# Output norm of the own rows split in prompt and sample part, norms by pairs of feature tiles, table loads called ahead, last copies shared by two engines

## The chip, the cores and the metric

The kernel runs as one program on the 8 cores of a Trainium2 chip. The cores do not exchange anything: each computes all that its own rows need. The time is that of the slowest core, in device microseconds (us); a lower time is better. One core has a matrix engine (TensorE, PE in the profile), a vector engine (VectorE, DVE), a scalar engine for activation functions (ScalarE, ACT), a general engine (GpSimd, POOL), and a sync engine (SyncE, SP) that here only issues transfers. Matmul results go to 8 accumulation banks, called `banks`.

## The reference, cut to what matters

Two layers over 1024 prompt rows and 4 sample rows for each core. Layer 0 is a recurrent mixer with an MLP. Layer 1 is differential attention with an MLP. Only the end of layer 1 is touched by the change:

```python
def diff_attn_mixer(h, lam, attend, W):
    q, k, v = jnp.split(h @ W['diff_w_qkv'], 3, axis=-1)
    ...
    o = attend(q, k, v, lam)
    o = (o * lax.rsqrt(jnp.mean(o * o, axis=-1, keepdims=True) + RMS_EPS)
         * W['diff_subln'].astype(F32) * (1.0 - LAMBDA_INIT))
    ...
# in trunk, for layer 1
    x = x + g_m * (y @ W['w_out'][layer])
    h = rmsnorm(x, W['norm_mlp'][layer]) * (1.0 + sc_f) + sh_f
    x = x + g_f * (jnp.square(jax.nn.relu(h @ W['w_up'][layer])) @ W['w_down'][layer])
return rmsnorm(x, W['norm_f']), ...
```

For the sample rows `attend` reads 16 cached pages of 128 keys and values, and the 4 new ones.

## The kernel before, in words

Every core runs layer 0 and the keys and values of layer 1 for all 1024 prompt rows. From the queries of layer 1 on it works only on its own rows: `OWN` = 128 prompt rows and `NS` = 4 sample rows, `TO` = 132 together. Their activations lie transposed: 128 features on the partitions, 8 feature tiles (`KT`), 132 columns in each. So a whole activation is 128x1056 elements, and a pair of feature tiles is 128x264. `m.xo` is the residual stream of these rows (tensor `x_own` in the profile), `m.oo` the attention output, `m.ho` the normed input of a product (both in `work`), `m.sqo` the squares and scratch, `m.ro` the reciprocal root, `m.mo` the hidden part of the MLP (all in `mix_buffer`).

The end of the program, in order:

1. **Sample attention.** PE turns the 16 key pages and scores them, ACT takes one exponential over 2048 columns, PE turns the probabilities (34 matmuls of 32 columns), DVE copies them (`pts_copied`), PE multiplies them with 16 value pages (272 small matmuls, `tensor_sample_attention`), DVE copies the result, PE turns it, and DVE puts it as 4 columns for each tile beside the prompt rows' attention output, which has been ready since before the sample attention (`oT_done`).
2. **Output norm.** ACT squares all of `m.oo`. PE sums over the partitions with a matrix of 1/1024 (three matmuls of 352 columns). ACT takes Ln and then Exp with factor -0.5, that is the reciprocal root, and each of the two needs its own function table, loaded by an ACT_TABLE_LOAD that the build puts in front. DVE multiplies (`o_normed`).
3. **w_out.** `own_items`: 4 weight items of 1 MB, each two halves of 128 output features by 8 feature tiles, 132 columns. An fp32 matmul shows as two records in the trace, so an item is 32 records and a group of four is 128. DVE adds each item's pair to `m.xo` (`own_residual`).
4. **Norm before the MLP.** ACT squares `m.xo` once all pairs are in, PE sums (`own_sums`, 8 matmuls, 16 records), ACT Ln and Exp, DVE three passes over 128x1056 (`own_norm`).
5. **MLP.** Four times: 4 items of w_up, ACT relu and DVE square by pairs, then 4 items of w_down. The first item of w_down waits for the squares of all four pairs (`own_hidden`).
6. **Final norm and output.** As 4, with two DVE passes, then PE turns the 8 tiles of prompt rows and the 8 of sample rows, ACT copies both out of the banks, and GpSimd issues the two transfers to `y_prompt` (512 KB) and `y_sample` (16 KB).

The weights come through a ring of four slots of 1 MB, `weight_ring`. SP issues the transfer of item n once item n-4 has been used by PE (`weights_used`), and for the w_out items also once the value pages that lay in the slot have been used. PE waits for `weights_in` of each item. All order is written out by hand for each engine in `tensor_program`, `vector_program`, `scalar_program`, `sync_program` and `gpsimd_program`; each engine runs its list in order, and `wait_ge(*when(step))` holds it until another engine has reached the step.

Of the kernel before, what the change touches and what calls it, by code (L numbers as in the profile page):

```python
# [165 lines left out]
def weight_stream(w):  # L166
# [22 lines left out]
    for kind, n in pair_order():  # L189
# [34 lines left out]
              "pts_copied os_ready os_copied os_turned os_done o_sq o_std o_normed",  # L224
# [458 lines left out]
def sync_program(nc, block, led, m, a, o):  # L683
# [3 lines left out]
    def _(sp):  # L687
# [33 lines left out]
        weights(AT_GLU + 4, N_ITEMS)  # L721


def gpsimd_program(nc, block, led, m, a, o):
# [3 lines left out]
    def _(pool):  # L728
# [141 lines left out]
        pool.wait_ge(*when("y_rows"))  # L870
        dma(o["y_prompt"][0], m.yout[:, 0, :], ("out",))
# [9 lines left out]
def tensor_program(nc, block, led, m):  # L881
# [4 lines left out]
    def _(pe):  # L886
# [343 lines left out]
        def own_items(n0, items, src, ready):  # L1230

            for n in range(n0, n0 + items):
# [66 lines left out]
        sq = m.sqo.rearrange("p k t -> p (k t)")  # L1299
        for c in range(3):  # L1300
            last = mm(banks[:, 4 + c, 0:KT * TO // 3], m.mean1[:, :], sq[:, c * KT * TO // 3:(c + 1) * KT * TO // 3])
        last.then_inc(*sig("pe", ("o_summed",)))
        own_items(AT_OUT[1], 4, m.oo, ("o_normed",))
        own_sums("mlp")
        for q in range(4):
            own_items(AT_MLP[1] + 8 * q, 4, m.ho, ("own_h", "mlp"))
            own_items(AT_MLP[1] + 8 * q + 4, 4, m.mo, ("own_hidden", q))
        own_sums("final")
        pe.wait_ge(*when("own_h", "final"))
        for h in range(KT):  # L1310
            tr(banks[:, h // 4, (h % 4) * P:(h % 4) * P + P], m.ho[:, h, 0:OWN])
# [379 lines left out]
def tensor_sample_attention(pe, led, m, mm, tr):  # L1691
# [27 lines left out]
    for b in range(NB):  # L1719
# [49 lines left out]
def vector_program(nc, block, led, m):  # L1769
# [5 lines left out]
    def _(ve):  # L1775
# [318 lines left out]
        vector_sample_attention(nc, led, m, V_)  # L2094
        ts(m.st[:, 0, 0:1], vec("diff_subln"), 1.0 - LAM0, ALU.mult)
        ve.wait_ge(*when("mod_biased", N_ADA - 1))
        for dst, src in ((m.g_m, m.modT[:, 1, G_M:G_M + 8, :]), (m.g_f, m.modT[:, 1, G_F:G_F + 8, :]),
# [1183 lines left out]
```

## Time and profile before

| what | us |
|---|---|
| median of 3 runs (lowest, highest) | 2527.48 (2525.02, 2539.22) |
| the profiled execution: its time | 2545.02 |
| its span on core 1, the slowest | 2543.3 |
| spans of cores 0 to 3 | 2526.8, 2543.3, 2542.5, 2536.5 |
| spans of cores 4 to 7 | 2525.0, 2509.8, 2502.7, 2511.7 |
| start of the w_out items, core 1 | 2359.36 |
| start of the w_up items, core 1 | 2387.77 |
| end of the last w_down item, core 1 | 2517.03 |

The part from the first sample value matmul (2338.25 on core 1) to the end takes the last 205 us of the span, 8% of it. It is a chain: in it usually one engine works and the others wait for it, except that weight transfers run beside the matmuls. Times in the timeline are start and duration, both in us from the start of the core's span; a number in brackets is the idle time of the engine before the row and what ended it. The page's share of busy time is an average over the whole program and tells nothing of this stretch.

### The profile page before, as it was taken

To read this page: it belongs to the slowest core of one execution; us is meant where nothing else is said; L and a number is where in the kernel's file an instruction comes from. 1 tells how busy PE (TensorE), PEld (TensorE's weight loads), DVE (VectorE), ACT (ScalarE), POOL (GpSimd) and SP (SyncE) were. 2 spreads that over 40 slices of the span, in tenths; PEclk is the share of its full clock that TensorE was granted. 3 is DMA by queue.
4 is the path that set the end of the run, shared out by engine and by line. 5 is a ranking of instruction groups with operands and counts; after the bars stand their busy time and mean duration, and the time that the engine had idled before them with its cause. 6 is when DMAs were issued, how large, how long until landed. Compare 5 with 4: busy or idle time off the path is not lost.

```text
span 2543.3 us, 45605 instructions; the slowest of 8 cores (2502.7 to 2543.3 us)
## 1 busy us (share of the span) xinstructions
PE 2208.6 (87%) x19645; PEld 1897.5 (75%) x19645; DVE 1166.7 (46%) x2196; ACT 714.1 (28%) x1282; POOL 71.9 (3%) x131
## 2 busy tenths in 40 slices
PE   3798998888889976698899999999998899767786
PEld 2455665656667865488899999999998898645786
DVE  3225554556655875223554454544546600262311
ACT  3434442434433222222511111112112511141101
POOL 1000000000001100000000000000000000102000
PEclk8799998989888989787899999999999999897898
DMA  7310210303332200041011111121111101315684
GB/s 228 109 41 18 76 35 18 110 19 118 101 103 50 89 32 1 17 133 41 27 50 50 34 50 50 34 67 34 50 51 34 34 17 35 115 67 199 187 250 136
DMA packets 150284, 185.10 MB, mean 73 GB/s; under 512 B 4410, under 2 KB 138961, under 8 KB 149828
## 3 DMA queue, kind: packets, MB, share of 16 engines
q1 hardware_dynamic: 142568, 161.54, 21.1%
q0 software_dynamic: 6624, 20.00, 2.5%
q8 instruction: 156, 2.56, 0.4%
q10 hardware_dynamic: 892, 0.65, 0.1%
q14 instruction: 44, 0.36, 0.0%
HBM read 176.02 MB, written 6.14 MB: 72 GB/s over the span
## 4 chain that ended last, share of the span: by engine, by line
PE 74%; DVE 12%; ACT 7%; issue 3%; DMA 3%; ACTq 1%; another core or an unknown queue 0%; SPq 0%; DVEq 0%; POOL 0%; POOLq 0%
PE banks L888 71%; PE banks L892 3%; DVE x_buffer L1789 3%; DVE work L1783 2%; DVE mix_buffer L1783 2%; DVE w_lo L1783 1%; ACT work L2665 1%; DMA weight_ring<-in_w_up 1%; ACT L2665 1%; DMA weight_ring<-in_diff_w_qkv 1%; DVE work L1789 1%; ACT x_buffer L2665 1%; ACT h_buffer L2665 1%; ACT work L2668 1%; DMA weight_ring<-in_w_ada 1%
## 5 line engine op out<-in xcount | busy, mean ns | idle before, releaser
L1789 DVE SCALAR_TENSOR_TENSOR x_buffer<-banks,modT,x_buffer 128x684 f32<-128x684 f32 (+2 forms) x408 | 234.5, 575 | 145.9 <-PE banks L888 134.3
L888 PE MATMUL banks<-h_hi,w_hi 128*128 128x342 f32 (+1 forms) x1152 | 251.7, 328 | 20.2 <-DVE h_lo L1783 19.6
L888 PE MATMUL banks<-h_lo,w_hi 128*128 128x342 f32 (+1 forms) x1152 | 251.1, 328 | 0.0
L888 PE MATMUL banks<-h_hi,w_lo 128*128 128x342 f32 (+1 forms) x1152 | 250.9, 327 | 0.0
L888 PE MATMUL banks<-h_buffer,weight_ring 128*128 128x342 f32 (+1 forms) x672 | 230.9, 478 | 14.0 <-ACT h_buffer L2665 7.4
L888 PE MATMUL banks<-work 64*64 64x64 f32 (+5 forms) x3584 | 197.8, 263 | 38.7 <-ACT x_buffer L2665 7.9
L1783 DVE TENSOR_TENSOR work<-work 128x64 f32<-128x64 f32 (+6 forms) x184 | 103.5, 563 | 258.7 <-ACT work L2665 253.5
L888 PEld LDWEIGHTS banks<-h_hi,w_hi 128*128 128x128 f32 x1152 | 200.6, 196 | 22.8 <-issue 22.8
L888 PEld LDWEIGHTS banks<-work 64*64 64x64 f32 (+4 forms) x3584 | 142.5, 138 | 91.1 <-issue 35.3
L888 PEld LDWEIGHTS banks<-h_hi,w_lo 128*128 128x128 f32 x1152 | 201.1, 196 | 0.0
L888 PEld LDWEIGHTS banks<-h_lo,w_hi 128*128 128x128 f32 x1152 | 200.7, 197 | 0.0
L888 PEld LDWEIGHTS banks<-h_buffer,weight_ring 128*128 128x128 f32 x672 | 122.8, 195 | 77.0 <-issue 26.8
L888 PE MATMUL banks<-hidden_hi,w_hi 128*128 128x342 f32 (+1 forms) x768 | 164.6, 322 | 6.9 <-DVE x_buffer L1789 6.9
L2668 ACT CAST w_hi<-weight_ring 128x2048 fp32r<-128x2048 f32 x44 | 83.9, 1908 | 298.6 <-PE banks L888 267.4
L2665 ACT ACTIVATE work<-banks 128x684 f32<-128x684 f32 (+5 forms) x118 | 59.6, 505 | 382.7 <-PE banks L888 379.7
L1783 DVE TENSOR_TENSOR w_lo<-weight_ring,w_hi 128x2048 fp32r<-128x2048 f32 x44 | 100.9, 2292 | 139.9 <-ACT w_hi L2668 139.4
L888 PE MATMUL banks<-hidden_lo,w_hi 128*128 128x342 f32 (+1 forms) x768 | 163.5, 321 | 0.0
L888 PE MATMUL banks<-hidden_hi,w_lo 128*128 128x342 f32 (+1 forms) x768 | 162.8, 320 | 0.0
L2668 ACT COPY work<-banks 128x128 f32<-128x128 f32 (+8 forms) x224 | 76.0, 339 | 250.1 <-PE banks L888 163.0
L888 PEld LDWEIGHTS banks<-hidden_hi,w_hi 128*128 128x128 f32 x768 | 128.2, 189 | 11.5 <-DVE x_buffer L1789 11.4
L888 PEld LDWEIGHTS banks<-hidden_hi,w_lo 128*128 128x128 f32 x768 | 130.3, 189 | 0.0
L888 PEld LDWEIGHTS banks<-hidden_lo,w_hi 128*128 128x128 f32 x768 | 129.5, 188 | 0.0
(296 smaller groups left out, 3302.8 us busy)
## 6 DMA issues: line engine op xcount, KB each, us to landing
weight_ring<-in_w_ada SPq DMA_DIRECT2D x48, 1024.0 KB, 6.1
weight_ring<-in_w_up SPq DMA_DIRECT2D x32, 1024.0 KB, 7.5
weight_ring<-in_w_down SPq DMA_DIRECT2D x32, 1024.0 KB, 6.3
weight_ring<-in_diff_w_qkv SPq DMA_DIRECT2D x12, 1024.0 KB, 7.0
weight_ring<-in_w_out SPq DMA_DIRECT2D x8, 1024.0 KB, 9.2
weight_ring<-in_w_in_ab SPq DMA_DIRECT2D x12, 512.0 KB, 6.1
x_spill<-x_buffer SPq DMA_DIRECT2D x1, 4112.0 KB, 24.7
x_buffer<-x_spill SPq DMA_DIRECT2D x1, 4112.0 KB, 17.9
```

The lines of the kernel that those rows point to most:

```text
L888: return nc.tensor.matmul(out, lhsT, rhs, start=start, stop=stop)
L892: return nc.tensor.transpose(out, in_, m.ident[0:k, 0:k])
L1783: do(v.tensor_tensor(out, x, y, op), *steps)
L1789: do(v.scalar_tensor_tensor(out=out, in0=x, scalar=s, in1=y, op0=o1, op1=o2), *steps)
L2665: do(nc.scalar.activation(out, x, f, bias=bias, scale=scale, **kw), *steps)
L2668: do(nc.scalar.copy(out, x), *steps)
```

## The change

Nothing that is computed changes. The edits:

- **Output norm in two parts.** The prompt rows' squares are taken right after the sample attention's exponential, and PE sums them (two matmuls of 512 columns, into banks 0 and 1) between `pts_copied` and the first value page. ACT takes Ln and Exp over 128x1024, and DVE scales, all beside PE's value matmuls. DVE's copies of gates and gains (`beside_values`) move there too. After the sample attention only 4 columns for each tile (128x32) are squared, summed, and scaled.
- **Norms by pairs.** Squares, sums, the multiplications of `own_norm`, and the matmuls that use them go by pairs of feature tiles (`own_x`, `own_squares`, `own_h`, `own_hidden` now have a pair number). The gain is multiplied in `own_residual`, before the reciprocal root is known. The first item of a group after a norm or after the hidden squares waits for pair after pair within its first half.
- **Table loads ahead.** `ready_for_log` is an Ln of one column right after an Exp, which brings Ln's table in before the next norm.
- **Last copies.** ACT copies columns 0 to 511 of the prompt rows' output. DVE copies columns 512 to 1023 and the sample rows. SP issues the transfer of `y_prompt`, GpSimd that of `y_sample`.

The core of the diff:

```diff
@@ sync_program
         weights(AT_GLU + 4, N_ITEMS)
+        for half in range(2):
+            sp.wait_ge(*when("y_rows", half))
+        sp.dma_start(o["y_prompt"][0], m.yout[:, 0, :]).then_inc(*sig("dma_out", ("y_out",), by=16))
+        sp.wait_ge(*when("y_out"))
@@ gpsimd_program
-        pool.wait_ge(*when("y_rows"))
-        dma(o["y_prompt"][0], m.yout[:, 0, :], ("out",))
+        pool.wait_ge(*when("y_rows", 1))
         dma(o["y_sample"][0], m.yout[0:NS, 1, :], ("out",))
@@ tensor_program, own_items
-                if n == n0:
+                if n == n0 and not by_pair:
                     pe.wait_ge(*when(*ready))
...
                     for k in range(KT):
+                        if by_pair and n == n0 and not half and k % 2 == 0:
+                            pe.wait_ge(*when(*ready, k // 2))
@@ tensor_program, own_sums
-            pe.wait_ge(*when("own_squares", step))
             for k in range(KT):
+                if k % 2 == 0:
+                    pe.wait_ge(*when("own_squares", step, k // 2))
@@ tensor_program, after the sample attention
-        for c in range(3):
-            last = mm(banks[:, 4 + c, 0:KT * TO // 3], m.mean1[:, :], sq[:, c * KT * TO // 3:(c + 1) * KT * TO // 3])
-        last.then_inc(*sig("pe", ("o_summed",)))
+        mm(banks[:, 3, 0:KT * NS], m.mean1[:, :], m.sqo[:, :, OWN:TO]).then_inc(*sig("pe", ("o_summed",)))
...
+            own_items(AT_MLP[1] + 8 * q, 4, m.ho, ("own_h", "mlp", 3) if q else ("own_h", "mlp"), q == 0)
+            own_items(AT_MLP[1] + 8 * q + 4, 4, m.mo, ("own_hidden", q), True)
@@ tensor_sample_attention
         pe.wait_ge(*when("pts_copied", b))
+        pe.wait_ge(*when("o_sq_own"))
+        for c in range(2):
+            last = mm(banks[:, c, :], m.mean1[:, :], m.sqo[:, 4 * c:4 * c + 4, 0:OWN])
+        last.then_inc(*sig("pe", ("o_summed_own",)))
@@ vector_program
+        def beside_values():
+            ts(m.st[:, 0, 0:1], vec("diff_subln"), 1.0 - LAM0, ALU.mult)
...
+            ve.wait_ge(*when("o_std_own"))
+            stt(m.oo[:, :, 0:OWN], m.oo[:, :, 0:OWN], m.st[:, 0, 0:1], m.ro[:, :, 0:OWN], ALU.mult, ALU.mult)
...
-                tt(m.xo[:, ks, :], m.xo[:, ks, :], m.sqo[:, ks, :], ALU.add, *([("own_x", step)] if k == 3 else []))
+                tt(m.xo[:, ks, :], m.xo[:, ks, :], m.sqo[:, ks, :], ALU.add, ("own_x", step, k))
+                if step in ("mlp", "final"):
+                    tt(m.ho[:, ks, :], m.xo[:, ks, :], m.gn[:, ks, :] if step == "mlp" else rep(norm_f[:, ks], TO), ALU.mult)
...
-            tt(m.ho, m.xo, mid(rstd, KT), ALU.mult)
...
+            for k in range(4):
+                ks = slice(2 * k, 2 * k + 2)
+                if step == "final":
+                    tt(m.ho[:, ks, :], m.ho[:, ks, :], mid(m.ro[:, 0, :], 2), ALU.mult, ("own_h", step, k))
+                    continue
+                tt(m.ho[:, ks, :], m.ho[:, ks, :], mid(m.ro[:, 0, :], 2), ALU.mult)
+                tt(m.ho[:, ks, :], m.ho[:, ks, :], m.sf[:, ks, :], ALU.add, ("own_h", step, k))
...
+        ve.wait_ge(*when("y_turned_rows"))
+        cp(m.yout[:, 0, 512:D], banks[:, 1, :])
+        cp(m.yout[0:NS, 1, :], banks[0:NS, 2:4, :].rearrange("p b c -> p (b c)"), ("y_rows", 1))
@@ scalar_program
+        def ready_for_log():
+            act(m.lam[:, 7:8], m.eps[:, 2:3], ACT.Ln)
...
+        act(m.sqo[:, :, 0:OWN], m.oo[:, :, 0:OWN], ACT.Square, ("o_sq_own",))
+        ac.wait_ge(*when("o_summed_own"))
+        act(own, banks[:, 0:2, :].rearrange("p b (k q) -> p (b k) q", q=OWN), ACT.Ln, scale=float(D // P), bias=m.eps[:, 0:1])
+        act(own, own, ACT.Exp, ("o_std_own",), scale=-0.5)
+        ready_for_log()
...
-            act(m.sqo, m.xo, ACT.Square, ("own_squares", step))
+            for k in range(4):
+                ks = slice(2 * k, 2 * k + 2)
+                ac.wait_ge(*when("own_x", step, k))
+                act(m.sqo[:, ks, :], m.xo[:, ks, :], ACT.Square, ("own_squares", step, k))
...
-        cp(m.yout[:, 0, :], banks[:, 0:2, :].rearrange("p b c -> p (b c)"))
-        cp(m.yout[0:NS, 1, :], banks[0:NS, 2:4, :].rearrange("p b c -> p (b c)"), ("y_rows",))
+        cp(m.yout[:, 0, 0:512], banks[:, 0, :], ("y_rows", 0))
```

How the order moves, at three places. ScalarE, from the sample attention's exponential to the norm before the MLP, as it stood before:

```order
L2665 ACTIVATE mix_buffer<-work 128x1056 [waits vector_sample,scalar_sample]
L2665 ACT_TABLE_LOAD [waits pe_o_summed]
L2665 ACTIVATE mix_buffer<-banks,eps 128x1056 [waits scalar_sample]
L2665 ACT_TABLE_LOAD
L2665 ACTIVATE mix_buffer<-mix_buffer 128x1056 [waits scalar_start]
```

And now, where the rows of 128x8x128 are the prompt rows' part, those of 128x8x4 the sample rows' part, and `lam<-eps` is `ready_for_log`:

```order
L2686 ACTIVATE mix_buffer<-work 128x8x128 [waits scalar_sample]
L2686 ACT_TABLE_LOAD [waits pe_sample]
L2686 ACTIVATE mix_buffer<-banks,eps 128x8x128 [waits scalar_sample]
L2686 ACT_TABLE_LOAD
L2686 ACTIVATE mix_buffer<-mix_buffer 128x8x128 [waits scalar_start]
L2686 ACT_TABLE_LOAD
L2686 ACTIVATE lam<-eps 128x1 [waits scalar_sample]
L2686 ACTIVATE mix_buffer<-work 128x8x4 [waits vector_sample,scalar_start]
L2686 ACTIVATE mix_buffer<-banks,eps 128x8x4 [waits pe_o_summed,scalar_sample]
L2686 ACT_TABLE_LOAD
L2686 ACTIVATE mix_buffer<-mix_buffer 128x8x4 [waits scalar_start]
L2686 ACT_TABLE_LOAD
```

Behind the wait for the sample sums there is one table load in place of two, and the last one stands behind the Exp.

TensorE, the sums of the norm before the MLP and the first w_up item, now (before, the sums had one wait for all 8, and the item one wait for all of `own_h`):

```order
L892 MATMUL banks<-mix_buffer,mean 128x132 [waits scalar_own]
L892 MATMUL banks<-mix_buffer,mean 128x132
...
L892 MATMUL banks<-work,weight_ring 128x132 [waits vector_own,slot0_weights_in]
L892 MATMUL banks<-work,weight_ring 128x132
L892 MATMUL banks<-work,weight_ring 128x132 [waits vector_own]
L892 MATMUL banks<-work,weight_ring 128x132
L892 MATMUL banks<-work,weight_ring 128x132 [waits vector_own]
L892 MATMUL banks<-work,weight_ring 128x132
L892 MATMUL banks<-work,weight_ring 128x132 [waits vector_own]
L892 MATMUL banks<-work,weight_ring 128x132 x9
```

Within the first item PE waits four times, each time for one pair; the pattern with `mix_buffer` in place of `work` stands at the first item of each w_down group.

VectorE, the norm before the MLP, before:

```order
L1783 TENSOR_TENSOR work<-x_own,mix_buffer 128x1056 [waits scalar_own,vector_own]
L1783 TENSOR_TENSOR work<-work,mix_buffer 128x1056 [waits vector_start] x2
```

and now, behind the wait for ScalarE's Exp:

```order
L1792 TENSOR_TENSOR work<-work,mix_buffer 128x264 [waits scalar_own,vector_start]
L1792 TENSOR_TENSOR work<-work,mix_buffer 128x264 [waits vector_start]
L1792 TENSOR_TENSOR work<-work,mix_buffer 128x264 [waits vector_own]
L1792 TENSOR_TENSOR work<-work,mix_buffer 128x264 [waits vector_start]
```

Three long passes became eight short ones, two for each pair, of which the first four rows stand here; the multiplication by the gain moved into the residual loop.

## Rows read from the trace of the kernel before

**Rows 1.** The page's first part: busy us, share of the span, instructions.
```profile
PE 2208.6 (87%) x19645; PEld 1897.5 (75%) x19645; DVE 1166.7 (46%) x2196; ACT 714.1 (28%) x1282; POOL 71.9 (3%) x131
```

**Rows 2.** The chain that ended last, core 1: start, us, what.
```profile
2338.25 10.10 PE banks L888 x272
...
2349.75 1.09 ACT mix_buffer L2665
...
2350.88 2.04 PE banks L888 x6
2352.93 6.43 issue
...
2380.36 7.41 issue
...
2436.76 1.12 issue
...
2472.22 29.04 PE banks L888 x256
...
2502.38 14.65 PE banks L888 x128
```

**Rows 3.** Timeline, core 1, output norm: start, us, engine, line, operation.
```profile
2353.01 1.28 ACT L2665 ACT_TABLE_LOAD   x1 [2.18 <-PE banks L888]
2354.30 1.14 ACT L2665 ACTIVATE mix_buffer<-banks,eps 128x1056 f32<-128x1056 f32 x1
...
2357.94 1.32 DVE L1789 SCALAR_TENSOR_TENSOR work<-work,mix_buffer 128x1056 f32<-128x1056 f32 x1 [4.32 <-ACT mix_buffer L2665]
```

**Rows 4.** Timeline, core 1: norm before the MLP, and first relu.
```profile
2376.16 0.43 DVE L1783 TENSOR_TENSOR mix_buffer<-banks,mix_buffer 128x264 f32<-128x264 f32 x1 [2.70 <-PE banks L888]
...
2378.29 2.07 PE L888 MATMUL banks<-mix_buffer,mean 128*128 128x132 f32 x16 [2.24 <-ACT mix_buffer L2665]
...
2381.74 0.37 ACT L2665 ACTIVATE mix_buffer<-banks,eps 128x132 f32<-128x132 f32 x1
...
2383.42 0.31 ACT L2665 ACTIVATE mix_buffer<-mix_buffer 128x132 f32<-128x132 f32 x1
2383.83 1.26 DVE L1783 TENSOR_TENSOR work<-x_own,mix_buffer 128x1056 f32<-128x1056 f32 x1 [6.77 <-ACT mix_buffer L2665]
...
2393.22 0.39 ACT L2665 ACTIVATE mix_buffer<-banks 128x264 f32<-128x264 f32 x1 [9.50 <-PE banks L888]
```

**Rows 5.** Timeline, core 1: a 512-column copy; final turns, copies and first output transfer.
```profile
2323.53 0.69 DVE L1792 COPY work<-banks 128x512 f32<-128x512 f32 x1 [6.35 <-remote]
...
2527.98 3.34 PE L892 MATMUL banks<-ident,work 128*128 128x128 f32 x16 [6.08 <-DVE work L1783]
2531.41 2.04 ACT L2668 COPY h_buffer<-banks 128x1024 f32<-128x1024 f32 x2 [6.14 <-PE banks L892]
2533.74 0.57 POOL L740 DMA_DIRECT2D out_y_prompt<-h_buffer  x1 [134.57 <-ACT h_buffer L2668]
```

**Rows 6.** Windows of 1 us, core 1: busy engines, granted clock, DMA share, GB/s.
```profile
2339.00:2340.00 1.00, 1.00 (x28) 0.67 (x20) 0.00 (x0) 0.00 (x0) 0.00 (x0) 0.50 0.00 0
...
2343.00:2344.00 1.00, 1.00 (x44) 0.84 (x40) 0.00 (x0) 0.00 (x0) 0.00 (x0) 0.95 0.06 16
```

**Rows 7.** Timeline of TensorE on core 2: output sums, w_up group.
```profile
2351.52 3.89 PE L888 MATMUL banks<-mix_buffer,mean 128*128 128x352 f32 x6 [1.53 <-ACT mix_buffer L2665]
...
2392.74 17.50 PE L888 MATMUL banks<-work,weight_ring 128*128 128x132 f32 x128 [7.42 <-issue]
```

**Rows 8.** Timeline of TensorE on core 3: last w_up item of a group.
```profile
2458.12 6.42 PE L888 MATMUL banks<-work,weight_ring 128*128 128x132 f32 x32 [5.82 <-DMA weight_ring<-in_w_up]
```

**Rows 9.** Windows of 20 us in the MLP, core 1 and then core 3.
```profile
2480.00:2500.00 20.00, 20.00 (x180) 20.00 (x180) 3.66 (x9) 1.17 (x3) 0.00 (x0) 1.00 0.98 298
...
2440.00:2460.00 20.00, 14.18 (x118) 13.98 (x117) 2.17 (x5) 1.17 (x3) 0.00 (x0) 0.91 0.83 227
```

**Rows 10.** Weight transfers of core 1 from 2340 us on, issue to landing.
```profile
DMA to landing us min/median/max: 5.1/8.4/13.1
```

More of the change, by code:

```diff
@@ L1228, in _, with own_items @@
         n_own = [0]
-        def own_items(n0, items, src, ready):
+        def own_items(n0, items, src, ready, by_pair=False):
             for n in range(n0, n0 + items):
@@ L1305, in _ @@
         for q in range(4):
-            own_items(AT_MLP[1] + 8 * q, 4, m.ho, ("own_h", "mlp"))
-            own_items(AT_MLP[1] + 8 * q + 4, 4, m.mo, ("own_hidden", q))
+            own_items(AT_MLP[1] + 8 * q, 4, m.ho, ("own_h", "mlp", 3) if q else ("own_h", "mlp"), q == 0)
+            own_items(AT_MLP[1] + 8 * q + 4, 4, m.mo, ("own_hidden", q), True)
         own_sums("final")
-        pe.wait_ge(*when("own_h", "final"))
         for h in range(KT):
+            if h % 2 == 0:
+                pe.wait_ge(*when("own_h", "final", h // 2))
             tr(banks[:, h // 4, (h % 4) * P:(h % 4) * P + P], m.ho[:, h, 0:OWN])
@@ L2093, in _ @@
                 stt(P0, P1, st[:, 8:9], P0, ALU.mult, ALU.add, ("probs", s - 1))
[L2094 to L2097, printed above, removed]
-                         (m.gn, m.gain[:, 1, 1, :, :]), (m.sf, m.modT[:, 1, SH_F:SH_F + 8, :])):
-            cp(dst[:, :, 0:OWN], rep(src[:, :, 0], OWN))
-            cp(dst[:, :, OWN:TO], rep(src[:, :, 1], NS))
+        def beside_values():
+            ts(m.st[:, 0, 0:1], vec("diff_subln"), 1.0 - LAM0, ALU.mult)
+            ve.wait_ge(*when("mod_biased", N_ADA - 1))
+            for dst, src in ((m.g_m, m.modT[:, 1, G_M:G_M + 8, :]), (m.g_f, m.modT[:, 1, G_F:G_F + 8, :]),
+                             (m.gn, m.gain[:, 1, 1, :, :]), (m.sf, m.modT[:, 1, SH_F:SH_F + 8, :])):
+                cp(dst[:, :, 0:OWN], rep(src[:, :, 0], OWN))
+                cp(dst[:, :, OWN:TO], rep(src[:, :, 1], NS))
+            ve.wait_ge(*when("o_std_own"))
+            stt(m.oo[:, :, 0:OWN], m.oo[:, :, 0:OWN], m.st[:, 0, 0:1], m.ro[:, :, 0:OWN], ALU.mult, ALU.mult)
+        vector_sample_attention(nc, led, m, V_, beside_values)
         ve.wait_ge(*when("o_std"))
-        stt(m.oo, m.oo, m.st[:, 0, 0:1], m.ro, ALU.mult, ALU.mult, ("o_normed",))
+        stt(m.oo[:, :, OWN:TO], m.oo[:, :, OWN:TO], m.st[:, 0, 0:1], m.ro[:, :, OWN:TO], ALU.mult, ALU.mult, ("o_normed",))
         n_own = [4]
+        norm_f = m.vecT[:, VEC["norm_f"][0]:VEC["norm_f"][0] + 8]
         def own_residual(gate, step):
@@ L3098, in _ @@
         scalar_sample_attention(nc, ac, led, m, act, cp)
+        def ready_for_log():
+            act(m.lam[:, 7:8], m.eps[:, 2:3], ACT.Ln)
+        own, ends = m.ro[:, :, 0:OWN], m.ro[:, :, OWN:TO]
+        act(m.sqo[:, :, 0:OWN], m.oo[:, :, 0:OWN], ACT.Square, ("o_sq_own",))
[3 more added lines that the diff above has]
+        ready_for_log()
         ac.wait_ge(*when("oT_done"))
-        act(m.sqo, m.oo, ACT.Square, ("o_sq",))
+        act(m.sqo[:, :, OWN:TO], m.oo[:, :, OWN:TO], ACT.Square, ("o_sq",))
         ac.wait_ge(*when("o_summed"))
-        ro = m.ro.rearrange("p k t -> p (k t)").rearrange("p (c t) -> p c t", c=3)
-        act(ro, banks[:, 4:7, 0:KT * TO // 3], ACT.Ln, scale=float(D // P), bias=m.eps[:, 0:1])
-        act(ro, ro, ACT.Exp, ("o_std",), scale=-0.5)
+        act(ends, banks[:, 3, 0:KT * NS].rearrange("p (k q) -> p k q", q=NS), ACT.Ln, scale=float(D // P), bias=m.eps[:, 0:1])
+        act(ends, ends, ACT.Exp, ("o_std",), scale=-0.5)
+        ready_for_log()
         def own_std(step):
-            ac.wait_ge(*when("own_x", step))
-            act(m.sqo, m.xo, ACT.Square, ("own_squares", step))
+            for k in range(4):
+                ks = slice(2 * k, 2 * k + 2)
+                ac.wait_ge(*when("own_x", step, k))
+                act(m.sqo[:, ks, :], m.xo[:, ks, :], ACT.Square, ("own_squares", step, k))
             ac.wait_ge(*when("own_summed", step))
@@ L3114, in _ @@
         own_std("mlp")
+        ready_for_log()
         i = 8
```

16 lines of the change are left out of this document (5 added, 11 removed).

## The prediction

> **What bounds the kernel now.** The page says that TensorE is busy for 87% of the span of 2543.3 us [rows 1], but that is an average over a long program, and the change touches only its last 205 us. So I went to the chain that ended last and read it in order of time from the sample values on [rows 2]. What the reader is to see there: in this stretch nothing runs twice over. TensorE works, then stands still while ScalarE and VectorE do a norm, then works again. Four kinds of holes show: 6.43 us before the w_out items, 7.41 us before the w_up items, 1.12 us before each of the four w_down groups (one stands in the rows), and the last norm with the output. The timelines then say what fills each hole [rows 3 to 5]. Beside it runs the weight stream, one 1.05 MB item for each of TensorE's. Two w_down/w_up groups in a row take 29.04 us for 8 items [rows 2], so 3.63 us an item or 0.1134 us a record, and that asks for 289 GB/s. A full window shows 298 GB/s [rows 9], so the stream keeps up, narrowly. TensorE's own chain ends last except where an item lands late.
>
> **Output norm.** Before, the value matmuls end at 2338.25 + 10.10 = 2348.35, and w_out starts at 2352.93 + 6.43 = 2359.36 [rows 2]: 11.01 us. Copies and turns up to the Square, which starts at 2349.75 [rows 2], take 1.40 of them and stay. The other 9.61: Square 1.08, sums 2.04, then 6.43 of two table loads at 1.28, a Ln of 1.14, an Exp of about 1.1 and a multiplication of 1.32 [rows 3], and hand-offs of 0.4 in all. After it, the same steps run over 32 columns. A ScalarE pass over 132 columns takes 0.31 to 0.37, over 264 it takes 0.39 [rows 4], so about 0.25 for 32; a VectorE pass over 264 takes 0.43 and over 1056 it takes 1.26 [rows 4], so 0.19 for 32; the one sum matmul 0.1. With one table load: 0.25 + 0.1 + 0.28 + 1.28 + 0.25 + 0.19 + 0.4 = 2.75. Gain 6.9.
>
> Against it stand two matmuls of 512 columns that are put ahead of the values. Three of 352 took 2.04 at the full clock [rows 2] and 3.89 at the half one on core 2 [rows 7]; by columns, 1024 cost 1.98 or 3.77. The granted clock is at the half level (1.2 GHz) when the values start and reaches the full one (2.4 GHz) only at about 2343 [rows 6]. So they run slow and cost 3.8. But those 3.8 us would pass before the values, which then meet the full clock that much sooner: of the 4.8 slow microseconds that the values had, 1 is left, and the other 3.8 hold work for 1.9. Net cost 1.9, between 0.1 (if the sums bring the clock up at once) and 3.8 (if the clock comes up as late after the values' start as now). I take 1.9, since the clock rose after a stretch of work and the sums are work too. ScalarE's Ln, three table loads and Exp (6.3 us by rows 3) and VectorE's copies and multiplication lie beside the 8 to 10 us of values, with 1 to 2 us to spare; if that cover were short, the os copy on VectorE would wait for it by as much. **Output norm together: 5.0 less.**
>
> **Norm before the MLP.** Before, from the end of w_out (2359.36 + 16.71 = 2376.07) to 2380.36 + 7.41 = 2387.77 [rows 2]: 11.70. After, from the same point: two VectorE passes on the last pair, 0.1 + 0.43 + 0.03 + 0.43 = 0.99 [rows 4]; its Square 0.09 + 0.39, so 1.47. The sums of the three earlier pairs run meanwhile, 12 of 16 records of 0.129 [rows 4], until 1.55; the last four, until 2.1. Ln without its load, 0.09 + 0.37, 2.56; one table load, 3.86; Exp, 4.19; two passes on the first pair, 0.1 + 0.89, and the start of TensorE at 5.24. Gain 6.5. Then TensorE eats a pair in 4 records, 0.45, while VectorE needs 0.92 for the next: three times 0.46 of stutter, 1.4, if the clock is up. It was not before: the w_up group on core 2 took 17.50 [rows 7] where 14.52 is the full-clock time. If the shorter hole (3.1 us in place of 7.4) leaves the clock at the full level, the stutter costs 1.4 and up to 3.0 of slow time goes; if it falls, a pair takes 0.9 and there is no stutter. Both come to about the same. **6.5 less**, between 5.1 and 8.1.
>
> **Table loads.** One of the two loads goes from each of three norms, and it is contained in the sums here; the rows say 1.28 each, the Ln starting 0.01 after its load ends [rows 3]. The Trainium skill, page "ScalarE: Activation LUTs", section "What ACT_TABLE_LOAD costs", counts a drain of about 1380 ns on top of the load, 2.66 us for a switch. By that three loads would be worth 8.0 in place of 3.9, and the forecast would be 4.1 lower. The rows show no such drain, neither before nor behind the load, so I go by them.
>
> **Hidden part.** The first w_down item waits 1.12 for relu and square of the last pair [rows 2], four times. Now it runs the first three pairs meanwhile, 12 records of 0.1134, 1.36, which is longer than the 1.12. So the whole hole closes: 4.5 at most. What comes late next is the stream: with the holes TensorE asks for 8 items in 30.2 us, 278 GB/s, and without them for 289. The landing took 8.4 us in the middle and 13.1 at most [rows 10], and three items of cover are 10.9. Core 3 already waited 5.82 for one item [rows 8] in a window that carried only 227 GB/s [rows 9]. I take 1.0 of the 4.5 as given back. **3.5 less**, between 0 and 4.5.
>
> The Trainium skill, page "HBM Reference", section "Specifications (TRN2)", gives some 358 GB/s as effective for a core. By it an item needs 2.9 us against TensorE's 3.63, no item would ever be late and the whole 4.5 would stay. The windows between 227 and 298 speak for less.
>
> **Final norm and output.** Before, the last w_down item ends at 2517.03: 2472.22 + 29.04, a hole of 1.12 and four more items of 14.65 together [rows 2]. The turns end at 2527.98 + 3.34 = 2531.32 [rows 5]: 14.3. After: as above up to Exp at 4.19; one VectorE pass for each pair, the first at 4.72, the last at 6.1; then the last two prompt turns, 0.4, and the eight sample turns, half of 3.34; 8.3 in all. Gain 6.0. The copies: ScalarE's two took 2.04; VectorE now has 0.69 for 512 columns [rows 5] and some 1.26 for four partitions of 1024 (the pass over 1056 in rows 4), 1.98, while ScalarE is done sooner. Gain 0.1. The output: GpSimd's start 0.29 after the copies' end and its issue of 0.57 [rows 5] for y_prompt give way to SP's. For SP's transfer of 512 KB the trace has only loads of 1 MB that landed in 5.1 at best [rows 10], so between 0.6 less and 1.4 more; both queues end in the same stretch, and I take 0. **6.1 less.**
>
> **Costs at nothing.** The extra VectorE pass in each residual lies in the 2.7 us in which VectorE waits for TensorE's next item [rows 4]. The last `ready_for_log` lies in the w_up group. VectorE's V rows (8 passes after the norm) end some 3 us before TensorE needs the last hidden pair; without that cover the first w_down item would wait.
>
> **The sum.** 5.0 + 6.5 + 3.5 + 6.1 = 21.1. The profiled execution took 2545.0 and would take 2523.9. It was 17.5 over the median of the runs, but the stretch has the same shape on all cores, so I take the same amount from the median: 2527.5 - 21.1 = 2506.4, said as 2507.
>
> **Rivals.** (1) The stream becomes the bound on the slowest core. For it: the demand rises to 289 against 298 at best, and stalls of 2 to 6 us exist already. Against: they are few. Then the 3.5 goes and some 4 of the norm's gain is waited for again: 21.1 - 7.5 = 13.6, 2514. (2) The clock keeps its full level over the shorter holes and comes up early in the values: 3 + 2 + 1 more at the three places, 2501. For: the 1.12 holes never lowered it. Against: core 2 was at the half level after a hole of 1.53 [rows 7]. (3) The moved work is not covered: the clock comes up late, the sums cost 3.8, and VectorE holds the os copy for 2: 4 less gain, 2511. (4) Slower than before: the stream falls so far that it takes all gains back. 28 items of 1.05 MB follow the four already in the ring; TensorE needs 101.6 for them. To lose 21.1 they must take 122.7, that is a rate under 239 GB/s for the whole MLP, in place of 270 to 298 with one window of 227. It would come from the eight cores asking more at the same time; at 230 GB/s it would be 2532. (5) The change does not do what it says: the Relus or Squares bring another table in, so that Ln's load comes back. The order shows no load there; it would give 3.9 back, 2511.
>
> **How the numbers follow.** Chances: the forecast, 2502 to 2511, 0.60; rival 1, 0.17; rival 2, 0.08; rivals 3 and 5, 0.10; rival 4, 0.02; something unseen, 0.03. What a measurement of this kernel can tell from no change is about 0.5%, 12.6 us; faster by more than that is below 2514.8. This takes in the forecast, rival 2, rivals 3 and 5 and most of rival 1: 0.87; within 0.5%: 0.10; slower: 0.03. The range reaches from 2498 (rival 2 with the spread of runs) to 2518 (rival 1 with it).
>
> **What would show it.** Right: in the new timeline the hole before w_out near 2.3 us, from sums to w_up near 3.1, no hole before w_down, one table load for each norm between sums and Exp, turns that end some 8.3 after the last w_down item, and no wait of TensorE for weights above 6 in all. The value stage should be longer by 1.9 with its sums. Wrong: waits for `weight_ring` in every group, VectorE late at the os copy, two loads in a norm, or a tail behind the copies that has grown.

## The result, and the profile after

The changed kernel takes 0.9923 of the time before, with a 95% interval of 0.9901 to 0.9944: of 2534.4 us, the median of before in the same runs, that is 19.5 us less (14 to 25). Its own median is 2512.5 us, against 2507 forecast and a range of 2498 to 2518. The profiled execution that came with the result was a disturbed one with a low clock, so all rows of after are from a second profile of the same kernel (`after_again`). Its slowest core is core 3, with a span of 2494.2 us.

The two profiles differ by 38.5 us in the mean span of their cores, but 16.4 of that lies ahead of the changed stretch, where nothing was changed; there one execution differs from another. So I compare stretches, each as the mean of the eight cores, read from TensorE's timeline of each core. The stretch begins where the 34 matmuls that turn the probabilities end; before, that is 1.06 ahead of the values.

| stretch, mean of 8 cores, us | before | after | difference | forecast |
|---|---|---|---|---|
| probabilities turned to start of w_out | 22.00 | 17.64 | -4.4 | -5.0 |
| w_out, 4 items | 16.63 | 16.96 | +0.3 | 0 |
| end of w_out to start of w_up | 11.92 | 5.54 | -6.4 | -6.5 |
| MLP, 32 items | 125.69 | 120.36 | -5.3 | -3.5 |
| of it waits for `weight_ring` | 1.59 | 1.69 | +0.1 | +1.0 |
| last w_down item to end of the turns | 14.26 | 8.68 | -5.6 | -6.0 |
| end of the turns to end of the span | 11.96 | 11.23 | -0.7 | -0.1 |
| all | 202.46 | 180.41 | -22.1 | -21.1 |

One line of this table is worth less than its decimals say: the MLP varies between executions of the same code by what the weight stream costs it. Three profiles of kernels with the old waits (this one, `split_only` and `before_sp` below) have 125.69, 123.32 and 124.20 there, 124.4 in the mean; four of the changed MLP (`after_again`, `no_ahead`, `early_sums`, `pool_waits`) have 119.9. By these the MLP lost 4.5.

TensorE's timeline of core 3 after the change (start, us, engine, line, operation, idle time before and what ended it), from the probabilities to the final turns; line 892 answers to 888 before, 896 to 892:

```profile
2305.09 7.23 PE L892 MATMUL banks<-work 128*128 128x32 f32 x34 [4.77 <-DVE work L1795]
2313.39 3.78 PE L892 MATMUL banks<-mix_buffer,mean 128*128 128x512 f32 x4 [1.06 <-DVE work L1801]
...
2325.09 0.62 PE L892 MATMUL banks<-work 4*4 4x128 f32 x16
2326.32 0.44 PE L896 MATMUL banks<-ident,work 128*128 128x128 f32 x2 [0.61 <-DVE work L1801]
2327.43 0.41 PE L892 MATMUL banks<-mix_buffer,mean 128*128 128x32 f32 x2 [0.67 <-ACT mix_buffer L2686]
2330.22 16.97 PE L892 MATMUL banks<-work,weight_ring 128*128 128x132 f32 x128 [2.38 <-issue]
2347.03 1.51 PE L892 MATMUL banks<-mix_buffer,mean 128*128 128x132 f32 x12
2348.77 0.72 PE L892 MATMUL banks<-mix_buffer,mean 128*128 128x132 f32 x4 [0.23 <-ACT mix_buffer L2686]
2352.74 17.70 PE L892 MATMUL banks<-work,weight_ring 128*128 128x132 f32 x128 [3.25 <-DVE work L1792]
2370.27 14.56 PE L892 MATMUL banks<-mix_buffer,weight_ring 128*128 128x132 f32 x128
...
2389.47 11.07 PE L892 MATMUL banks<-work,weight_ring 128*128 128x132 f32 x96 [1.03 <-DMA weight_ring<-in_w_up]
...
2430.79 14.56 PE L892 MATMUL banks<-mix_buffer,weight_ring 128*128 128x132 f32 x128
2445.19 14.56 PE L892 MATMUL banks<-work,weight_ring 128*128 128x132 f32 x128
2459.59 14.56 PE L892 MATMUL banks<-mix_buffer,weight_ring 128*128 128x132 f32 x128
...
2475.73 0.72 PE L892 MATMUL banks<-mix_buffer,mean 128*128 128x132 f32 x4 [0.22 <-ACT mix_buffer L2686]
2479.13 3.80 PE L896 MATMUL banks<-ident,work 128*128 128x128 f32 x16 [2.69 <-DVE work L1792]
```

What to see, against [rows 2]: the hole of 6.43 before w_out is 2.38, the hole of 7.41 before w_up is 3.25, and the w_down group that starts at 2370.27 has no bracket, so its hole of 1.12 is gone. From the start of one w_down group to the start of the next it was 30.16 (2472.22 to 2502.38 in [rows 2]) and is 28.80 (2430.79 to 2459.59), so a closed hole gives 1.36. That is the 1.12 of its bracket and 0.24 more: the two groups between holes made a row of 29.04, where two groups without a hole start 28.80 apart. In exchange there is a new row of 3.78, the two matmuls of 512 columns in front of the values. And both first groups still take 16.97 and 17.70 where a full-clock group takes 14.56. The windows of 1 us of the same core say why (busy time of PE, PEld, DVE, ACT, POOL, then granted clock, DMA share, GB/s):

```profile
2317.00:2318.00 1.00, 1.00 (x21) 0.65 (x24) 0.27 (x2) 0.75 (x1) 0.00 (x0) 0.53 0.00 0
2318.00:2319.00 1.00, 1.00 (x44) 0.88 (x40) 0.00 (x0) 0.99 (x2) 0.00 (x0) 1.00 0.00 0
...
2328.00:2329.00 1.00, 0.00 (x0) 0.00 (x0) 0.00 (x0) 0.98 (x2) 0.00 (x0) 0.59 1.11 386
...
2334.00:2335.00 1.00, 1.00 (x7) 1.00 (x6) 0.00 (x0) 0.00 (x0) 0.00 (x0) 0.50 0.27 94
2335.00:2336.00 1.00, 1.00 (x10) 1.00 (x10) 0.00 (x0) 0.00 (x0) 0.00 (x0) 1.00 0.08 29
...
2352.00:2353.00 1.00, 0.26 (x1) 0.29 (x2) 0.93 (x3) 0.99 (x2) 0.00 (x0) 0.53 0.18 62
...
2358.00:2359.00 1.00, 1.00 (x7) 1.00 (x6) 0.96 (x2) 0.00 (x0) 0.00 (x0) 0.55 0.00 0
2359.00:2360.00 1.00, 1.00 (x11) 1.00 (x10) 1.00 (x1) 0.27 (x1) 0.00 (x0) 1.00 0.06 16
```

The clock fell to its half level (1.2 GHz) in each of the two holes, short as they are now, and came back 4.8 and some 6 us after TensorE had gone on (at 2335 and 2359). It came up behind the moved sums, at 2318, so the values behind them ran at the full level (2.4 GHz) from then on.

ScalarE and VectorE in the first two of the three norms, core 3:

```profile
2327.15 0.23 ACT L2686 ACTIVATE mix_buffer<-work 128x32 f32<-128x32 f32 x1 [3.60 <-DVE work L1801]
2327.93 0.29 ACT L2686 ACTIVATE mix_buffer<-banks,eps 128x32 f32<-128x32 f32 x1 [0.56 <-PE banks L892]
2328.24 1.28 ACT L2686 ACT_TABLE_LOAD   x1
2329.54 0.23 ACT L2686 ACTIVATE mix_buffer<-mix_buffer 128x32 f32<-128x32 f32 x1
...
2329.87 0.25 DVE L1798 SCALAR_TENSOR_TENSOR work<-work,mix_buffer 128x32 f32<-128x32 f32 x1 [2.82 <-ACT mix_buffer L2686]
...
2349.59 0.37 ACT L2686 ACTIVATE mix_buffer<-banks,eps 128x132 f32<-128x132 f32 x1 [0.87 <-PE banks L892]
2349.98 1.28 ACT L2686 ACT_TABLE_LOAD   x1
2351.27 0.31 ACT L2686 ACTIVATE mix_buffer<-mix_buffer 128x132 f32<-128x132 f32 x1
2351.60 1.28 ACT L2686 ACT_TABLE_LOAD   x1
2351.69 3.71 DVE L1792 TENSOR_TENSOR work<-work,mix_buffer 128x264 f32<-128x264 f32 x8 [3.02 <-ACT mix_buffer L2686]
```

Against [rows 3, 4]: between the sums and Exp there is one load of 1.28 in place of two. The one that was called ahead stands at 2351.60, where VectorE already works and nobody waits for it. The Ln over 32 columns takes 0.29 where it took 1.14 over 1056.

The end, same core:

```profile
2483.02 0.59 ACT L2689 COPY h_buffer<-banks 128x512 f32<-128x512 f32 x1 [4.48 <-PE banks L896]
2483.03 1.94 DVE L1801 COPY h_buffer<-banks 128x512 f32<-128x512 f32 x2 [2.56 <-PE banks L896]
2485.05 0.36 SPq L725 DMA_DIRECT2D out_y_prompt<-h_buffer  x1
2485.26 0.51 POOL L745 DMA_DIRECT2D out_y_sample<-h_buffer  x1 [118.37 <-DVE h_buffer L1801]
```

Against [rows 5]: the copies take 1.95 in place of 2.04, as expected. But behind the last of these rows the span goes on for 8.4 us, and SP's waits say that only 2.3 of them are the landing:

```profile
SPq L672 <- PEq L672: 6.2, 1, 6.2
SPq L672 <- DMA out_y_prompt<-h_buffer: 2.3, 1, 2.3
```

### The profile page after: what moved, and what is told of

Its sections match the earlier page's. It is cut to its first block, busy times and chain, and to the rows that moved or that the text cites. A ratio compares the mean times of both kernels' runs of the same rounds, so it can differ in the third digit from the quotient of the medians.

```text
span 2640.5 us, 45647 instructions; the slowest of 8 cores (2577.4 to 2640.5 us)
## 1 busy us (share of the span) xinstructions
PE 2364.1 (90%) x19645; PEld 2008.8 (76%) x19645; DVE 1170.8 (44%) x2214; ACT 718.4 (27%) x1295; POOL 72.3 (3%) x130
## 4 chain that ended last, share of the span: by engine, by line
PE 76%; DVE 8%; issue 7%; ACT 7%; DMA 2%; ACTq 0%; SPq 0%; DVEq 0%; POOL 0%; POOLq 0%
PE banks L892 73%; PE banks L896 3%; DVE work L1792 2%; DVE x_buffer L1798 2%; ACT work L2686 1%; DVE mix_buffer L1792 1%; ACT x_buffer L2686 1%; DVE work L1798 1%; ACT L2686 1%; DMA weight_ring<-in_diff_w_qkv 1%; ACT h_buffer L2686 1%; DVE w_lo L1792 1%; ACT work L2689 1%; DMA weight_ring<-in_w_ada 1%; DMA weight_ring<-in_w_out 0%
## 5 line engine op out<-in xcount | busy, mean ns | idle before, releaser
L892 PE MATMUL banks<-h_buffer,weight_ring 128*128 128x342 f32 (+1 forms) x672 | 276.6, 555 | 13.6 <-ACT h_buffer L2686 7.4
L892 PE MATMUL banks<-h_hi,w_hi 128*128 128x342 f32 (+1 forms) x1152 | 260.6, 338 | 20.2 <-DVE h_lo L1792 19.6
L892 PE MATMUL banks<-h_lo,w_hi 128*128 128x342 f32 (+1 forms) x1152 | 259.4, 337 | 0.0
L892 PE MATMUL banks<-work 64*64 64x64 f32 (+5 forms) x3584 | 218.3, 284 | 28.8 <-ACT x_buffer L2686 7.8
L892 PEld LDWEIGHTS banks<-h_hi,w_hi 128*128 128x128 f32 x1152 | 209.9, 207 | 22.5 <-issue 22.5
L892 PEld LDWEIGHTS banks<-work 64*64 64x64 f32 (+4 forms) x3584 | 158.8, 153 | 89.1 <-issue 40.0
L892 PEld LDWEIGHTS banks<-h_buffer,weight_ring 128*128 128x128 f32 x672 | 142.8, 227 | 93.8 <-issue 30.7
L892 PEld LDWEIGHTS banks<-h_lo,w_hi 128*128 128x128 f32 x1152 | 209.9, 207 | 0.0
L892 PEld LDWEIGHTS banks<-h_hi,w_lo 128*128 128x128 f32 x1152 | 209.6, 207 | 0.0
L892 PEld LDWEIGHTS banks<-hidden_hi,w_hi 128*128 128x128 f32 x768 | 136.6, 204 | 6.6 <-DVE x_buffer L1798 5.8
```

Of the source, the lines that this page charges most:

```text
L892: return nc.tensor.matmul(out, lhsT, rhs, start=start, stop=stop)
```

## The experiments

The theory under test is the sum itself: each stretch is worth what its serial steps take. The rivals were a weight stream that takes the gain back, a clock that changes the terms, loads that cost more than their row, and later one on the end of the program. Stretches are again means over the cores.

**The changed kernel again.**

> The changed kernel once more, for a profile of it beside the parts. By the step-by-step sum: 17 to 23 us less than before (ratio 0.991 to 0.993); holes of TensorE: 2.3 to 2.4 before w_out, 3.1 to 3.3 before w_up, none before w_down, turns ended 8.3 after the last w_down item; value stage with its sums 1.9 longer than before. By the rival that the weight stream takes back what the closed holes give: waits for weight_ring on most cores, 4 us or more in all, and the MLP from w_up start to last w_down end as long as before less 2 at most.

Measured: ratio 0.9926 (0.9892 to 0.9961), the table above. The sum stands, but for two of its steps: the value stage with its sums is 2.5 longer (13.13 against 10.60) where 1.9 was expected, and the turns end 8.7 behind the last w_down item, not 8.3. The rival does not come at its size: waits for `weight_ring` are 1.69 us in the mean, 2.91 on the worst core, and the MLP is 5.3 shorter. But seven cores of eight wait now, where three did.

**The output norm alone**, on the kernel before, without loads called ahead:

```diff
+        pe.wait_ge(*when("o_sq_own"))
+        for c in range(2):
+            last = mm(banks[:, c, :], m.mean1[:, :], m.sqo[:, 4 * c:4 * c + 4, 0:OWN])
...
+        mm(banks[:, 3, 0:KT * NS], m.mean1[:, :], m.sqo[:, :, OWN:TO]).then_inc(*sig("pe", ("o_summed",)))
...
+        stt(m.oo[:, :, 0:OWN], m.oo[:, :, 0:OWN], m.st[:, 0, 0:1], m.ro[:, :, 0:OWN], ALU.mult, ALU.mult)
```

> Before, with the output norm in two parts alone, without any table load called ahead. If the sums of the prompt rows cost 1.9 net at the slow clock: from the end of pts_copied to the start of w_out 3.7 less than before (5.0 less the 1.3 of the load that comes back), time 3 to 4 us less, ratio near 0.9985. If they cost their full 3.8: 1.8 less. If they cost nearly nothing: 5.5 less.

Measured: its times are too few for a ratio. The profile has 18.97 from the probabilities to w_out against 22.00, 3.0 less where 3.7 was expected. The 22.00 is itself loose: the same stretch, unchanged, took 22.67 in `hidden_only` and 23.19 in `before_sp`, where more cores ran the three old sums at the half clock. The value stage is the better place to read the price: with the sums in front it takes 13.17 against 10.60, so 2.6, between 1.9 and 3.8 and nearer to the first.

**The wait for the hidden squares by pairs alone**, on the kernel before:

```diff
                     for k in range(KT):
+                        if by_pair and n == n0 and not half and k % 2 == 0:
+                            pe.wait_ge(*when(*ready, k // 2))
...
+            own_items(AT_MLP[1] + 8 * q + 4, 4, m.mo, ("own_hidden", q), True)
```

> Before, with the wait for the hidden squares by pairs alone. If TensorE's own chain bounds the MLP: four holes of 1.12 gone, 4.5 us less, ratio 0.9982. If the weight stream does: the holes before w_down are gone and the same time comes back as waits for weight_ring, 0 to 2 us less.

Measured: ratio 0.9989 (0.9962 to 1.0015), which tells neither case from no change. The profile does tell: the four holes of 1.12 are gone on every core, the waits for `weight_ring` are 1.42 against 1.59, and the MLP takes 120.12 against 125.69. That is more than the 4.5 that I gave the holes, and the reason is that a hole costs 1.36 and not the 1.12 of its bracket: four are 5.4. Without the waits the MLP takes 118.70 against 124.10, which is these 5.4.

**Without the loads ahead:**

```diff
-        ready_for_log()
```

in all three places.

> The changed kernel without the three Ln calls of one column. If a table load costs the 1.28 us that its row shows: three holes longer by 1.3 each, 3.9 us more than the changed kernel. If a load also costs a drain of 1.38: 8.0 us more. If the loads were hidden anyway: no difference, and the holes stay as in the changed kernel.

Measured: the hole stretches are longer by 1.29 (before w_out), 1.28 (before w_up) and 1.33 (before the turns), 3.9 together. The stretch as a whole takes 183.06 against 180.41, only 2.7 more, in the main because this execution lost less to the weight stream (waits of 0.79 in place of 1.69, and an MLP of 118.85 in place of 120.36). In time: 0.9939 (0.9906 to 0.9971), beside 0.9926 for the changed kernel, which the intervals don't separate. A load costs what its row shows and no drain beside it.

**The sums of the prompt rows under the sample exponential:**

```diff
+        pe.wait_ge(*when("o_sq_own"))
+        for c in range(2):
+            last = mm(banks[:, 6 + c, :], m.mean1[:, :], m.sqo[:, 4 * c:4 * c + 4, 0:OWN])
+        last.then_inc(*sig("pe", ("o_summed_own",)))
         pe.wait_ge(*when("s_coef", b))
...
         pe.wait_ge(*when("pts_copied", b))
-        pe.wait_ge(*when("o_sq_own"))
...
+        pe.wait_ge(*when("o_ln_own"))
```

> The changed kernel with the prompt rows' squares taken after the fourth page copy, and their two sum matmuls put into TensorE's hole of 4.77 us under the sample exponential, in banks 6 and 7. If the sums cost the path what they add in front of the values (3.64 us, less what the clock gains by them): the sums vanish from the path, the values start 1.07 after the probabilities' turn as before the change, and the way from there to w_out is 2.5 us shorter than in the changed kernel if the clock comes up no later for the values, but only 0 to 1 us shorter if the values then start at the half clock again and last 9.5. Time 0 to 2.5 less than the changed kernel.

Measured: 15.10 from the probabilities to w_out, 2.5 less than 17.64. The values last 9.46 and start at the half clock, as in the kernel before. (My second case had the right stretch and a wrong sum: 1.07 + 9.46 in place of 4.70 + 8.43 is 2.6 less, not 0 to 1.) The rows of its core 2 show the sums in the hole of 4.77 that they leave 1.05 of:

```profile
2304.24 3.78 PE L892 MATMUL banks<-mix_buffer,mean 128*128 128x512 f32 x4
2309.08 7.23 PE L892 MATMUL banks<-work 128*128 128x32 f32 x34 [1.05 <-DVE work L1796]
2317.38 1.89 PE L892 MATMUL banks<-h_buffer,work 128*4 128x128 f32 x32 [1.07 <-DVE work L1802]
```

So the price of the sums where the change put them is some 2.5 net. (From the turn's end to the values' end, the seven profiles with the sums in front have 13.1 to 13.8, the five without them 10.5 to 11.0.) There is a gain ahead of the stretch as well, which the 15.10 leaves out: the 34 matmuls that turn the probabilities follow the sums and take 6.2 in the mean, down to 5.1 on three cores, where they took 7.2, so that they end 1.0 sooner after the matmuls before the hole (10.97 in place of 12.00). Time: 0.9889 (0.9864 to 0.9914).

**Constant matmuls in the holes**, to ask what the clock costs:

```diff
+        def keep_busy(n):
+            for _ in range(n):
+                mm(banks[:, 5, 0:P], m.mean1[:, :], m.mean1[:, :])
...
+        keep_busy(6)
         own_items(AT_OUT[1], 4, m.oo, ("o_normed",))
         own_sums("mlp")
+        keep_busy(8)
...
         own_sums("final")
+        keep_busy(6)
```

> The changed kernel with matmuls of the constant 1/1024 matrix with itself (128 columns, result never read) put into three holes of TensorE: 6 before w_out, 8 before w_up, 6 before the final turns. They change nothing that is computed. If the short holes are what drops the clock: granted clock stays at the full level in them, w_out takes 14.6 in place of 16.9, the first w_up group 16.0 in place of 17.6, the final turns 2.2 less, 5 to 6 us less than the changed kernel in all. If the clock falls for another reason: groups as long as in the changed kernel, and up to 1 us more where the added matmuls outlast the hole.

Measured: w_out takes 15.35 against 16.96, the turns end 0.7 sooner, the MLP without its waits takes 117.9 against 118.7; 2.3 less in all (178.08), where 5 to 6 were expected. The direction is that of the theory, and the size is less than half, since the clock held only on some cores: on three w_out takes the full-clock 14.64, on four the first w_up group runs at the full level, on five the turns take 2.71. The rows of core 4:

```profile
2326.23 1.58 PE L892 MATMUL banks<-mean 128*128 128x128 f32 x12
2328.77 14.64 PE L892 MATMUL banks<-work,weight_ring 128*128 128x132 f32 x128 [0.96 <-issue]
...
2345.54 1.95 PE L892 MATMUL banks<-mean 128*128 128x128 f32 x16
2348.95 0.69 PE L892 MATMUL banks<-work,weight_ring 128*128 128x132 f32 x4 [1.46 <-DVE work L1800]
2349.79 0.72 PE L892 MATMUL banks<-work,weight_ring 128*128 128x132 f32 x4 [0.16 <-DVE work L1800]
2350.73 0.72 PE L892 MATMUL banks<-work,weight_ring 128*128 128x132 f32 x4 [0.21 <-DVE work L1800]
2351.66 13.32 PE L892 MATMUL banks<-work,weight_ring 128*128 128x132 f32 x116 [0.22 <-DVE work L1800]
2364.82 14.56 PE L892 MATMUL banks<-mix_buffer,weight_ring 128*128 128x132 f32 x128
```

The last rows show the stutter by pairs at the full clock. The brackets add up to 0.59, but a row of four records is also longer than their share of a long row, so the price is read from starts: the group takes 15.87 (2348.95 to 2364.82) where one without a stutter takes 14.40. That is 1.5, as the prediction had it (1.4). On core 2 w_out still took 17.24, so filling some two thirds of a hole holds the clock on some cores, not on all. Time: 0.9906 (0.9877 to 0.9936).

**Half the bytes of the stream in the MLP:**

```diff
                 for src, c0, cols in stream[n]:
+                    if n >= AT_MLP[1] + 4:
+                        cols = cols // 2
```

> The changed kernel with half the bytes in each weight transfer of the last MLP from its fifth item on; so half of the weights of that MLP are missing, TensorE's work is the same. If TensorE's own chain bounds the MLP: no wait for weight_ring, the MLP takes 118.7 (the 120.4 of the changed kernel less its 1.7 of such waits). If the stream also slows TensorE's matmuls themselves, clearly below 118.

Measured, in one profile: no wait for `weight_ring` on any core, MLP 117.58 against 120.36. The first w_up group, whose own items keep all their bytes, is 0.35 of these 2.8 shorter (16.62 against 16.97), which is not the stream's. The seven groups behind it take 100.96 on every core, with no gap, against 103.39 in the mean in the changed kernel. So the stream costs 2.4 us after the change, of which the brackets show 1.69. Read in the same way, it costs 1.2 in the mean of the three profiles with the old holes (2.4, 0.7, 0.5) and 2.2 in that of the five without them (`after_again`, `no_ahead`, `early_sums`, `pool_waits`, `hidden_only`): closing the holes gives some 1.0 back to it.

**The end of the program.** Both outputs issued by SP:

```diff
+        sp.dma_start(o["y_sample"][0], m.yout[0:NS, 1, :]).then_inc(*sig("dma_out", ("y_out",), by=16))
...
-        pool.wait_ge(*when("y_rows", 1))
-        dma(o["y_sample"][0], m.yout[0:NS, 1, :], ("out",))
-        pool.wait_ge(*when("out"))
```

> The changed kernel with y_sample issued by SP too, behind y_prompt. The stretch from the end of the copies to the end of the span was 9.85 before and 9.21 after the change. If what counts there is GpSimd's issue of its last transfer (0.28 + 0.51, and some 8.4 behind it in both): the stretch gets shorter by 0.3 to 0.8. If it is the landing of the last transfer and a fixed end: as in the changed kernel within 0.2.

Measured: neither case. From the turns to the end it takes 5.56 in place of 11.23, 5.7 less. (Cores 4 and 5, whose MLP took 140 us here, are left out of this mean; their end took 5.53 too.) Time: 0.9888 (0.9869 to 0.9907). That called for a new theory, and for two runs. First the same edit on the kernel before:

> The kernel before, with y_prompt and y_sample issued by SP in place of GpSimd, nothing else. If the end of the program waits for GpSimd whenever its last act is a transfer (it did for 6.2 us after the landing in the changed kernel, and 0.2 where SP issued both): turns' end to span's end 6.3 in place of 11.96, 5.7 less, ratio 0.9977. If that needs something else of the change: within 0.5 of before.

Measured: 5.61 in place of 11.96, 6.4 less where 5.7 was expected, and 0.9960 (0.9925 to 0.9994). It needs nothing of the change. Then SP issues both, but GpSimd waits for the rows and the landing and issues nothing:

```diff
         pool.wait_ge(*when("y_rows", 1))
-        dma(o["y_sample"][0], m.yout[0:NS, 1, :], ("out",))
-        pool.wait_ge(*when("out"))
+        pool.wait_ge(*when("y_out"))
```

> The changed kernel with both outputs issued by SP, but GpSimd waits for y_rows and then for their landing as its last act, and issues nothing. If GpSimd's transfer costs the 5.7 at the end: turns' end to span's end stays at 5.5. If GpSimd is late because it comes late to its end at all: 11 again, or the 5.5 plus what its end takes.

Measured: 11.16. So it is not GpSimd's transfer. It is that GpSimd comes late to its end: with its last wait past, the program takes some 6 us more, whether it moved data or not. SP's wait at the end of core 2, first with `pool_waits`, then with `sp_both`:

```profile
SPq L672 <- PEq L672: 5.8, 1, 5.8
```

```profile
SPq L672 <- PEq L672: 0.2, 1, 0.2
```

The trace names TensorE's sequencer as the one that ends this wait, since it shows no instruction of GpSimd there; the pair of runs, which differ in GpSimd's last act alone, says which engine it is. What GpSimd does in these 6 us no row shows, and it stays open. Time of `pool_waits`: 0.9891 (0.9852 to 0.9929), too wide to show the 6 us beside `sp_both`; this verdict rests on the profiles.

**The parts that gained, together**: early sums, filled holes, both outputs by SP, and

```diff
-        cp(m.yout[:, 0, 512:D], banks[:, 1, :])
...
-        cp(m.yout[:, 0, 0:512], banks[:, 0, :], ("y_rows", 0))
+        cp(m.yout[:, 0, :], banks[:, 0:2, :].rearrange("p b c -> p (b c)"), ("y_rows", 0))
```

> The changed kernel with the parts that gained, together: own sums under the sample exponential, constant matmuls in the three holes, both outputs by SP, and ScalarE copying all prompt rows while VectorE copies the sample rows. If the gains add: 180.4 from the probabilities' turn to the end in the changed kernel, less 2.6, 2.4, 5.7 and 0.7, 169; 33 us less than before, ratio 0.987. If they overlap (the weight stream waits more as TensorE runs faster): waits for weight_ring above 3 us on most cores and 172 to 174, ratio 0.989.

Measured: 168.24 in the stretch, where 169 was the sum; w_out at 14.70, the end at 4.84. The ratio is 0.985 (0.9812 to 0.9887), so 38 us less than before (29 to 48), against 0.9926 (0.9892 to 0.9961) for the changed kernel in its own comparison: it beats both. The gains add; TensorE waits 2.17 for the stream in the mean, 5.78 on the worst core.

## Why the prediction was right, and where its steps missed

The forecast said 21.1 us less and the eight cores show 22.1 in the stretch, 19.5 in time. The mechanism was the right one, a serial chain whose links each lost about what their rows say. That the total came within 1.0 is in part luck: the MLP and the end gave 2.4 more than forecast, and the output norm, w_out, the norm and the turns together 1.4 less. Point by point:

- **Reading the last 205 us and not the busy share** was right: the whole gain lies there.
- **Output norm, 5.0:** 4.4. Missed was the net price of the moved sums. I took 1.9; it is 3.64 for the sums less 1.11 for the quicker values, 2.5, and `early_sums` gives the same from the other side. The 1.9 rested on 4.8 slow microseconds at the start of the values, read on core 1 alone. Over the eight cores the clock came up 2.5 to 5.5 us after their start, 3.8 in the mean, so there was less slow time to give back; and on core 0 the values now stood still for 0.90. The path behind the values took 4.51 where I had 4.15; it was 11.40 in the mean and not the 11.01 of core 1, so its gain is the 6.9 of the forecast.
- **Norm before the MLP, 6.5:** 6.4. Its start was to be 5.24 behind w_out and is 5.54. The clock did fall in the shorter hole, and with it no stutter showed on core 3, as the text had it for that case. At the full clock the stutter costs 1.5, where I had 1.4 (`fill_holes`). That both cases come to about the same was not so: the first group takes 15.87 with the full clock and the stutter, and up to 17.5 with the clock that fell.
- **Table loads, 1.28 each:** shown by `no_ahead`, 3.9 for three. The Trainium skill's page "ScalarE: Activation LUTs", section "What ACT_TABLE_LOAD costs", adds a drain; an estimate by its 2.66 us for a switch is 8.0 for the three. Here the Exp starts 0.01 after its load ends (2349.98 + 1.28, then 2351.27), and the measurement decides.
- **Hidden part, 3.5:** 5.3 in this pair of profiles, 4.5 over all of them, and here the term was mis-sized. The holes closed fully (4.49 in their brackets), but each was worth 1.36: the 0.1134 us a record came from a row of 29.04 that ends at a hole, and 28.80 is what 256 records take without one. So the 4.5 "at most" was 5.4. The 1.0 that I let the stream take back is what it took in the mean of the profiles. Between the two profiles of the table it took 0.1 in waits, but that is chance: the profile before had twice the stream's usual cost. The stream rival (1), with 7.5 given back, falls: its whole cost after the change is 2.4.
- **Final norm and turns, 6.0:** 5.6. The turns ran at the half clock on core 3, 3.80 where I had started from core 1's 3.34.
- **The end, 0.1:** 0.7, and this is the step that failed in kind. I wrote that "both queues end in the same stretch, and I take 0". The queue does not matter there. GpSimd's own end does, and the change shortened it only by one issue of 0.57. Had I asked what fills the 8.4 us behind the last issue, I would have found that no row fills them, and that the change left 5.7 lying.
- **Rivals:** the clock that stays up (2) did not come. The full cost of 3.8 for the sums (3) did not either. No load came back (5), and nothing came near the slower case (4).

## What to carry to other kernels

In a serial tail, add up the links one by one, and count the time from the last instruction to the end of the span as a link too; let an engine that is slow to end do its last act early. Work that is moved off a chain should go under a wait that is already there, not in front of the next link: the same two matmuls cost some 2.5 us before the values and nothing under the exponential. Waiting by pairs closes a hole wholly only if the work of the earlier pairs (1.35 us here) is longer than the wait for the last one (1.12). And take what a hole costs from start to start of the groups around it, not from its bracket: 1.36 against 1.12 here, and 1.5 against 0.59 for the stutter.

## What the runs showed of the hardware that was not expected

- GpSimd's late end: from the end of the final turns to the end of the span 11.2 us when GpSimd waits for the last rows, with or without a transfer of its own, and 5.6 when it was done long before; 5.6 us of the span for a wait (`pool_waits` against `sp_both`).
- The granted clock fell to its half level in holes of 2.38 and 3.25 us of TensorE, and the groups behind them were 2.4 and 3.1 longer than at the full level. Matmuls with constants in some two thirds of the hole brought w_out back to the full-clock 14.64 on three cores of eight, while one still took 17.24.
- A weight stream that was asked for 278 and, with the holes closed, for 291 GB/s took some 1.0 us back of the 5.4 that closing them gives: it costs TensorE 1.2 in the mean of three profiles before and 2.2 in the mean of five after, and a single pair of profiles shows anything from nothing to 2.
